# Twenty of 36 own-token projection blocks leave the projection window and run inside attention and the block merges, 96 columns wide

### Which function is being tuned?

```python
h = rmsnorm(h_res, norm1_g[l])
proj = h @ w_in[l]
(fq, fk, fv, f_logit, gq, gk, gv, b_logit, a_logit, gz, gate_logit) = jnp.split(proj, IN_SPLIT, axis=-1)
...
y_a = fox_attention(fq, fk, fv, log_f).reshape(B_, L, FOX_W) @ w_branch_a[l]
qkv = jax.nn.silu(causal_dwconv(jnp.concatenate([gq, gk, gv], axis=-1), gdn_conv_w[l]))
...
o_b = gated_delta_rule(gq, gk, gv, beta, g)       # needs the inverse of unit lower triangular chunks
o_b = rmsnorm(o_b, gdn_norm_g[l]).astype(x.dtype) * jax.nn.silu(gz.reshape(B_, L, GDN_HEADS, GDN_HEAD_DIM))
y_b = o_b.reshape(B_, L, GDN_W) @ w_branch_b[l]
gates = jax.nn.sigmoid(gate_logit).reshape(B_, L, N_BRANCH, D)
mixed = gates[:, :, 0] * y_a + gates[:, :, 1] * y_b
h_res = h_res + mixed @ w_out[l]
# then rmsnorm, w_up, a causal depthwise convolution, silu gate, w_down
```

### What was edited?

The first 16 own units (`fq`, `gq`, half of `z`) stay in the window, one after the first quarter of each kv unit from the second on. The other 20 are loaded behind the last kv unit. Twelve run in attention, three in step 1 and one in each of steps 2 to 10, and eight in the merges, one after each stage of two merges. Their groups use banks 6 and 7; the merges' results that lay in banks 4 to 7 move to 2 to 5. ScalarE takes groups 4 to 6 in attention and 7 and 8 after each half of the merges. The work of VectorE on `z` and on the gates moves from attention to steps 2, 4 and 6 of the recurrence. The own products all stream 96 columns, of which 66 or 70 are used; the input buffer is padded for this. The exponential for `q` is now held in the first gate's buffer. The branch weights (`a`, `b`) are loaded behind the late own units. The load and store of the solved blocks stand ahead of the load of late unit 10 (first half) and 14 (second half).

```diff
+EARLY_OWN = 16
+EARLY_GROUPS = EARLY_OWN // BANK_BLOCKS
+LATE_OWN = [("own", i) for i in range(EARLY_OWN, len(OWN_UNITS))]
+LATE_IN_HEAD = {1: 3}
+LATE_IN_HEAD.update({n: 1 for n in range(2, FOX_HEADS + 3)})
+HEAD_OWN = sum(LATE_IN_HEAD.values())
+HEAD_GROUPS = {2: EARLY_GROUPS, 6: EARLY_GROUPS + 1, 10: EARLY_GROUPS + 2}
...
-    own = [("own", i) for i in range(len(OWN_UNITS))]
+    own = [("own", i) for i in range(EARLY_OWN)]
...
-            if u and (q == 1 or (q == 3 and u % 2)):
+            if u and q == 1:
                 own_step()
...
-UNITS = [("kv" if s[0] == "split" else "own", s[1]) for s in STEPS if s[0] in ("split", "own")] + POST
+UNITS = [("kv" if s[0] == "split" else "own", s[1]) for s in STEPS if s[0] in ("split", "own")] + LATE_OWN + POST
...
-                if POST[2] in units:
+                if LATE_OWN[HEAD_OWN - 2] in units:
                     from_lanes(0)
-                if POST[RING] in units:
+                if LATE_OWN[HEAD_OWN + 2] in units:
                     from_lanes(1)
...
-            def own_products(out, unit, x, tiles, at=0):
-                for k in range(tiles):
-                    mm = nc.tensor.matmul(out, unit_tile(unit, at + k), x[:, k, :], start=(k == 0),
-                                          stop=(k == tiles - 1))
+            def own_products(out, unit, first):
+                for k in range(KD):
+                    at = k * Q_IN + first
+                    mm = nc.tensor.matmul(out, unit_tile(unit, k), h_own_flat[:, at:at + WIDE], start=(k == 0),
+                                          stop=(k == KD - 1))
                 return mm
...
-            pe.wait_ge(sem("own_taken"), OWN_GROUPS)
+            pe.wait_ge(sem("own_taken"), EARLY_GROUPS)
+            late = iter(LATE_OWN)
             for n in range(FOX_HEADS + 3):
                 if n < FOX_HEADS:
                     scores(n)
                 if n == 0:
                     aqk(0)
-                if n == 3:
-                    pe.wait_ge(SIDE_FREE, len(SIDE_STEPS))
+                for _ in range(LATE_IN_HEAD.get(n, 0)):
+                    own(next(late)[1])
                 if 0 <= n - 2 < FOX_HEADS:
                     turn_probs(n - 2)
...
                 for stage in (seen_by_second, merge_second, seen_by_third, merge_third):
                     for k in range(HALF_MERGES):
                         stage(half * HALF_MERGES + k)
+                    own(next(late)[1])
+            pe.wait_ge(sem("own_taken"), OWN_GROUPS)
...
-                elif n == 2:
-                    dve.wait_ge(sem("own_taken"), OWN_GROUPS)
-                    nc.vector.scalar_tensor_tensor(z[:], z[:], 1.0, o_raw[:], ALU.add, ALU.mult
-                                                   ).then_inc(sem("z_woven"), 1)
-                elif n in (4, 6):
-                    g = gate[n // 2 - 2]
-                    nc.vector.tensor_scalar(g[:], g[:], 0.5, 0.5, ALU.mult, ALU.add).then_inc(sem("gates"), 1)
...
+                if n == 2:
+                    dve.wait_ge(sem("own_taken"), OWN_GROUPS)
+                    nc.vector.scalar_tensor_tensor(z[:], z[:], 1.0, o_raw[:], ALU.add, ALU.mult
+                                                   ).then_inc(sem("z_woven"), 1)
+                elif n in (4, 6):
+                    g = gate[n // 2 - 2]
+                    nc.vector.tensor_scalar(g[:], g[:], 0.5, 0.5, ALU.mult, ALU.add).then_inc(sem("gates"), 1)
```

More of the change, by code:

```diff
@@ L151, in window_schedule @@
                 steps += early.get(u, [])
-            if q == 0 and u == FIRST_FK + 1:
+            if q == 0 and u == 3 * BANK_BLOCKS + 1:
                 steps.append(("q_silu", 0))
@@ L249, in build_trunk @@
         ring = sb(ctx, "ring", [P, RING, UNIT])
-        h_own = sb(ctx, "h_own", [P, KD, Q_IN])
+        h_own_flat = sb(ctx, "h_own", [P, KD * Q_IN + WIDE - OWN])
         gate = [sb(ctx, f"gate{s}", [P, KD, OWN]) for s in range(2)]
@@ L267, in build_trunk @@
             q_g = sb(mixing, "q_g", [P, HEADS, OWN])
-            e_own = q_in[:, :, 0:OWN]
+            e_own = gate[0]
             decay_own = sb(mixing, "decay_own", [T, HEADS, OWN])
@@ L349, in blocks_of @@
             return buf[:, 0:n * w].rearrange("p (j t) -> p j t", t=w)
+        h_own = blocks_of(h_own_flat, KD, Q_IN)
         own_sq, fox_o = blocks_of(own_sq_flat, HEADS), blocks_of(fox_o_flat, FOX_BLOCKS)
@@ L420, in wait_low, with own_bank @@
                 engine.wait_ge(sem("w_lo_mlp"), ON_VECTOR.index(m) + 1)
+        def own_bank(group):
+            return (4 if group < EARLY_GROUPS else 6) + group % 2
         def input_low(engine, ops, k):
@@ L668, in own @@
                     pe.wait_ge(sem("own_taken"), group - 1)
+                if group == EARLY_GROUPS and j == 0:
+                    pe.wait_ge(SIDE_FREE, len(SIDE_STEPS))
                 wait_loaded(pe, ("own", i))
+                if i == 0:
+                    pe.wait_ge(sem("ones"), 1)
                 wide = OWN_UNITS[i][0] == "gq"
                 w = Q_IN if wide else OWN
-                own_products(ps[:, 4 + group % 2, j * w:(j + 1) * w], ("own", i), h_own[:, :, Q_IN - w:], KD
-                             ).then_inc(UNIT_USED, 1)
+                own_products(ps[:, own_bank(group), j * w:j * w + WIDE], ("own", i), Q_IN - w).then_inc(UNIT_USED, 1)
             def k_sum(i):
@@ L855, in merge_second @@
                                      start=True, stop=True)
-                    mm = nc.tensor.matmul(ps[B1, 4 + n % 2, at], x_t_blocks[B1, half, q, :], merge_mx[B1, n % 2, at],
+                    mm = nc.tensor.matmul(ps[B1, 2 + n % 2, at], x_t_blocks[B1, half, q, :], merge_mx[B1, n % 2, at],
                                           start=True, stop=True)
@@ L865, in seen_by_third @@
                     bank, at = divmod(i, MERGE // 2)
-                    mm = nc.tensor.matmul(ps[B2, 6 + bank, at * 2 * TB:(at + 1) * 2 * TB], m_t[B01, half, c, j, B2],
+                    mm = nc.tensor.matmul(ps[B2, 4 + bank, at * 2 * TB:(at + 1) * 2 * TB], m_t[B01, half, c, j, B2],
                                           inv[B01, half, q, :], start=True, stop=True)
@@ L1171, in own_take @@
                 w = Q_IN if what == "gq" else OWN
-                src = ps[:, 4 + group % 2, 0:BANK_BLOCKS * w]
+                src = ps[:, own_bank(group), 0:BANK_BLOCKS * w]
                 if what in ("fq", "gq"):
@@ L1178, in own_take @@
                 else:
+                    if what == "ga":
+                        act.wait_ge(sem("q_g"), 1)
                     mm = nc.scalar.activation(flat(gate[what == "gb"][:, blocks, :]), src, ACT.Tanh, scale=0.5)
@@ L1271, in _ @@
                     take_turned(n - 2)
+                if n in HEAD_GROUPS:
+                    own_take(HEAD_GROUPS[n])
             act.wait_ge(sem("weighed"), FOX_HEADS)
@@ L1290, in _ @@
                                              ).then_inc(sem("merged"), 1)
+                own_take(EARLY_GROUPS + 3 + half)
             for n, (c, half) in enumerate(CHAINS):
@@ L1365, in _ @@
             nc.vector.memset(own_sq_flat[:, HEADS * OWN:], 0.0)
+            nc.vector.memset(h_own_flat[:, KD * Q_IN:], 0.0)
             nc.vector.memset(fox_o_flat[:, FOX_BLOCKS * OWN:], 0.0)
@@ L1604, in aqk @@
                                         ).then_inc(sem("a_t"), 1)
-                nc.vector.tensor_tensor(q_g[:], q[:], e_own, ALU.mult).then_inc(sem("q_g"), 1)
+                nc.vector.tensor_tensor(q_g[:], q[:], e_own[:], ALU.mult).then_inc(sem("q_g"), 1)
                 dve.wait_ge(sem("a_t"), 1)
@@ L1677, in _ @@
                     nc.vector.tensor_scalar(inv[B1, half, MERGES[n][1], B0],
-                                            ps[B1, 4 + n % 2, 0:MERGE * TB].rearrange("p (q t) -> p q t", t=TB),
+                                            ps[B1, 2 + n % 2, 0:MERGE * TB].rearrange("p (q t) -> p q t", t=TB),
                                             -1.0, None, ALU.mult).then_inc(sem("x_second"), 1)
@@ L1684, in _ @@
                     nc.vector.tensor_copy(merge_mx[B2, n % 2, :].rearrange("p (b w) -> p b w", b=2),
-                                          ps[B2, 6:8, 0:MERGE * TB]).then_inc(sem("mx_third"), 1)
+                                          ps[B2, 4:6, 0:MERGE * TB]).then_inc(sem("mx_third"), 1)
             def take_block(n, which):
```

### What did one profiled run look like?

The page is one execution under the profiler, slowest core; times in us unless marked ns, Lnnn a source line. Parts: engine busy times, 40 slices in busy tenths (PEclk is TensorE's granted clock), DMA queues, the critical chain, the costliest instruction groups (busy, mean ns, idle before and its releaser), DMA issues.

```text
span 572.5 us, 9614 instructions; the slowest of 8 cores (568.3 to 572.5 us)
## 1 busy us (share of the span) xinstructions
PE 505.6 (88%) x3900; PEld 447.2 (78%) x3900; DVE 372.4 (65%) x650; ACT 223.7 (39%) x365; POOL 197.4 (34%) x141
## 2 busy tenths in 40 slices
PE   0399999999999999999579898999989988878986
PEld 0299999999999999989558788999989644444543
DVE  3853884473176545679966442798414499999995
ACT  4555425242542442530113421111230677656651
POOL 1742312213113122248860020000031486556674
PEclk9999999999999999999777855899898999888989
DMA  8905333633333534344000643000697999866300
GB/s 232 310 2 165 128 118 107 203 115 124 121 122 104 172 99 129 104 109 148 11 19 22 191 132 131 18 2 1 199 330 266 334 330 317 297 241 230 138 1 18
DMA packets 32160, 83.59 MB, mean 146 GB/s; under 512 B 12067, under 2 KB 12067, under 8 KB 32117
## 3 DMA queue, kind: packets, MB, share of 16 engines
q1 hardware_dynamic: 26072, 80.55, 42.5%
q10 hardware_dynamic: 5693, 1.15, 1.1%
q0 software_dynamic: 352, 1.28, 0.7%
HBM read 81.62 MB, written 1.36 MB: 145 GB/s over the span
## 4 chain that ended last, share of the span: by engine, by line
PE 57%; DVE 32%; issue 4%; DMA 3%; ACT 3%; ACTq 0%; SPq 0%; DVEq 0%; POOLq 0%
PE ps L609 19%; PE ps L661 8%; DVE mlp_lo L490 7%; PE ps L962 7%; DVE ff_conv L1810 4%; DVE ff_u_lo L1830 3%; DVE tanh_out L457 3%; DVE conv_out L461 2%; PE ps L893 2%; PE ps L917 2%; PE ps L866 2%; PE ps L875 2%; PE ps L619 2%; PE ps L928 2%; DVE ff_conv L1807 2%
## 5 line engine op out<-in xcount | busy, mean ns | idle before, releaser
L564 POOL TENSOR_TENSOR w_lo<-ring,w_hi 128x1024 fp32r<-128x1024 f32 x24 | 58.1, 2422 | 149.0 <-ACT w_hi L1054 148.9
L609 PE MATMUL ps<-h_hi,w_hi 128*128 128x268 f32 (+1 forms) x384 | 83.7, 300 | 1.4 <-POOL w_lo L564 1.4
L609 PE MATMUL ps<-h_lo,w_hi 128*128 128x268 f32 (+1 forms) x384 | 79.8, 290 | 0.0
L609 PE MATMUL ps<-h_hi,w_lo 128*128 128x268 f32 (+1 forms) x384 | 79.8, 290 | 0.0
L661 PE MATMUL ps<-h_own,ring 128*128 128x66 f32 (+1 forms) x576 | 68.1, 272 | 0.0
L661 PEld LDWEIGHTS ps<-h_own,ring 128*128 128x128 f32 x576 | 67.5, 192 | 0.0
L609 PEld LDWEIGHTS ps<-h_hi,w_hi 128*128 128x128 f32 x384 | 61.7, 193 | 2.3 <-POOL w_lo L564 1.5
L609 PEld LDWEIGHTS ps<-h_lo,w_hi 128*128 128x128 f32 x384 | 61.2, 192 | 0.0
L609 PEld LDWEIGHTS ps<-h_hi,w_lo 128*128 128x128 f32 x384 | 61.2, 193 | 0.0
L490 POOL TENSOR_TENSOR mlp_lo<-ring,mlp_hi 128x1024 fp32r<-128x1024 f32 x10 | 25.3, 2535 | 101.2 <-ACT mlp_hi L1321 101.2
L1497 DVE SCALAR_TENSOR_TENSOR conv_out<-ps,prm,conv_out 128x528 f32<-128x528 f32 x48 | 36.6, 763 | 19.0 <-ACT conv_out L1114 18.0
(11 more groups left out here) (279 smaller groups left out, 1068.2 us busy)
## 6 DMA issues: line engine op xcount, KB each, us to landing
ring<-in_w_units SPq DMA_DIRECT2D x86, 512.0 KB, 5.0
late<-in_w_units SPq DMA_DIRECT2D x8, 2048.0 KB, 10.3
m_mem<-in_w_units SPq DMA_DIRECT2D x4, 2048.0 KB, 9.5
v_mem<-in_w_units SPq DMA_DIRECT2D x4, 1536.0 KB, 9.7
x_in<-in_x_t SPq DMA_DIRECT2D x4, 528.0 KB, 7.9
x_t_blocks<-tri_solved SPq DMA_DIRECT2D x6, 96.0 KB, 3.9
sel_raw<-in_selects POOLq DMA_DIRECT2D x1, 512.0 KB, 10.2
small_raw<-in_w_small SPq DMA_DIRECT2D x1, 384.0 KB, 11.0
```

The source lines that it names most:

```text
L564: nc.gpsimd.tensor_tensor(w_lo[:, u % 2, :], ring[:, slot, :], w_hi[:, u % 2, :].bitcast(F32), ALU.subtract).then_inc(sem("w_lo"), 1)
L609: mm = nc.tensor.matmul(out[:, half, :], a(s, k), x[:, k, HALO - halo + half * HL:HALO + (half + 1) * HL], start=start and n == 0, stop=st ...
```

### How long did it take before?

| | |
|---|---|
| time, median of 3 runs | 574.31 us (572.41 to 576.31) |
| the profiled execution: time | 574.51 us |
| its span on the slowest core (core 4) | 572.5 us; all cores 568.3 to 572.5 |
| TensorE matmul busy | 505.6 us, 88% |
| VectorE / ScalarE / GpSimd busy | 372.4 / 223.7 / 197.4 us |
| mean granted TensorE clock, by core | 0.927 to 0.938 of full speed |
| own products (L661), 576 records | first at 43.1 us, last at 277.7 us |
| stages on core 4, roughly | window to 285 us, attention to 323, merges to 358, recurrence to 403, branch and output products to 440, MLP to the end |

### Faster or slower?

The kernel now needs 4.8% more time.

| | before | after |
|---|---|---|
| time, median | 575.31 us (4 runs; 574.31 without the disturbed one) | 601.86 us (4 runs, 599.7 to 602.49) |
| ratio after / before | | 1.0475, 95% interval 1.044 to 1.0511 |
| span of the profiled execution, slowest core | 572.5 us (core 4) | 600.6 us (core 7) |
| all cores | 568.3 to 572.5 us | 593.5 to 600.6 us |
| mean granted clock, by core | 0.927 to 0.938 | 0.906 to 0.928 |

The change makes the kernel 4.75% slower. One of the four executions of the kernel before (615.37 us) was disturbed and is left out of the ratio.

The account below looks back on a forecast made before the run. TensorE was taken to bound the window until about 251 us; -24 (window) + 12 (attention) + 5 (merges) + 1 (recurrence) = -6 us gave 568 us, 8 times in 10 between 559 and 581.

Parts of the forecast that it names:

- with a clock of about 0.8: Merges: eight blocks among them raise the clock from 0.53 to about 0.8, some 40 us with waits against 35, 5 more.
- the strongest way to the other side: Merges: clock stays 0.53 despite full blocks, stage grows by 26 us instead of 5; kernel 589 us, or about 580.
- 14 x 1.73 = 24.2 us come off the path: Window: 16 own blocks instead of 30 run before the solves, each 1.73 us of TensorE, so 24.2 us are saved.
- 46 us of TensorE work at full clock and 4 of idle time: Attention: twelve blocks add 20.8 us, fill softmax waits and hold the clock near 1.0; 12 us given back against 38.
- The width: Own products: streaming 96 columns for 66 should cost nothing, as the loads of the weights set the pace.
- The small terms: Recurrence: VectorE's work on z and gates adds about 1 us; the solves' stretch was given nothing.

### Why was the prediction wrong?

The prediction was 568 us, faster by 1%, from -24 us in the window, +12 in attention, +5 in the merges and +1 in the recurrence. Measured were 601.86 us, slower by 4.75%.

**The main cause: eight own blocks stand one by one between the merges, where TensorE runs at 1.2 GHz.** Of the sum, the step that failed most is the merges' "with a clock of about 0.8", 5 us more for the stage: it assumed that full-size blocks, standing singly, lift the clock of the merges. They didn't, but for one short moment on one core: the merges' clock was 0.52 before and 0.52 after, a block took 3.66 us there against 1.76 in attention, and the stage grew from 34.0 to 62.1 us, by 28.1 us where 5 were forecast. With the same eight blocks in the window again the kernel took 580.69 us. With them in one run between the two halves of the merges it took 584.14 us: the clock was at 0.55 in the run's first 5.5 us and full behind them, so that eight blocks took 16.9 us and the stage 46.4. The forecast did name this outcome as the strongest way to the other side (the clock stays at 0.53 and the stage grows by 26 us), and 28.1 came; it held the other course for likelier.

The Trainium skill, in "TensorE: Matmul & The Clock Gate", section "What's actually happening", says that "the default state is throttled, and activity releases the throttle". By that rule the run of eight lifts the clock, and the trace agrees (0.55, then 1.00). By the same page, section "HAM oscillation — how this bites in real kernels", it is idle stretches of TensorE, waits for data, that bring the clock down again. The merges differ from both: TensorE is busy for 59.33 of 62.1 us there, with no long wait, and the mean clock is 0.52 all the same, so a busy TensorE is not enough here. The products that TensorE runs there are small, as three lines of the kernel before show (in the merges, and last in attention; part of the array, then the operand that is streamed):

```profile
L866 PE MATMUL ps<-inv,m_mem 64*24 64x64 f32 x96 | 10.9, 310 | 2.3 <-DVE state L1684 2.3
L875 PE MATMUL ps<-x_t_blocks,state 24*64 24x24 f32 x96 | 10.6, 276 | 0.0
...
L785 PE MATMUL ps<-fk,fq_head 128*66 128x264 f32 x32 | 12.8, 489 | 4.9 <-DVE fq_head L1618 3.5 <-ACT prob L1256 1.4
```

They stream 24, 32 or 64 columns, where attention's stream 66 to 264. Whether that is the reason for the low clock is not shown: no run changed it alone.

**The window gave back 13.0 us where 24.2 were forecast.** The step "14 x 1.73 = 24.2 us come off the path" held only while TensorE alone set the pace. The start of the high-part cast of a kv unit on ScalarE marks how far the window is. Counted from one, the solves begin with the 22nd unit. The casts of the 14th and the 22nd, in the timeline of ScalarE, before and after (start us, us, line, operation):

```profile
149.60 1.05 ACT L1054 CAST w_hi<-ring 128x1024 fp32r<-128x1024 f32 x1
...
237.98 1.05 ACT L1054 CAST w_hi<-ring 128x1024 fp32r<-128x1024 f32 x1
```

```profile
138.89 1.05 ACT L1076 CAST w_hi<-ring 128x1024 fp32r<-128x1024 f32 x1
...
224.69 1.05 ACT L1076 CAST w_hi<-ring 128x1024 fp32r<-128x1024 f32 x1
```

The 14th comes 10.7 us earlier, with 11 own blocks done instead of 17: 6 x 1.73 = 10.4 us, the full gain. The 22nd comes 13.3 us earlier, with 16 done instead of 29: the next seven blocks, 12.1 us of TensorE work, brought 2.6. From the 14th unit on the side steps go back and forth between TensorE, VectorE and ScalarE, and TensorE, idle for 3.6 us between 110 us and the solves before, is idle for 13.4 us after. This stretch shrinks little, whatever own work is taken out of it: from the 14th cast to the 22nd it took 88.4 us with twelve own blocks in it, 85.8 us with five, 84.2 us with seven (in the run with eight blocks back in the window), and 83.2 us with one product in eight left of the five. In the last of these, with seven eighths of the window's 16 blocks left out, some 22 us of work, the solves began 11.8 us earlier than in the changed kernel, and 9.1 of these came ahead of the 14th unit. The prediction took a TensorE that was busy all the time (100% of the last 15 us before the solves, 97% from 110 us on) as a bound for any amount of work taken away; it is one only until the next chain is reached, and nothing in a busy share says how near that is.

**Attention came near its forecast, but in part by luck.** Forecast were 46 us of TensorE work at full clock and 4 of idle time, 12 us more than the 38 before. On the slowest cores it was 11.0 us more: 48.6 us busy at a clock of 0.96 (0.80 before) and 0.5 us idle. That the twelve blocks fill the waits and hold the clock up is borne out; the work was 2.6 us longer than forecast and the idle time 3.5 us shorter, and the two misses cancel. The 38 us of before were no common length either: core 4 was busy in them for 32.3 us at a clock of 0.80, where core 0 of the same execution needed 29.1 us at 0.88. On the other seven cores attention took 33.5 to 35.8 us before, and on all eight 48.7 to 49.6 us after, so the usual growth was about 15 us.

**The width** was forecast to cost nothing and cost next to nothing: 1.76 against 1.73 us a block at full clock, and with 66 columns put back alone the changed kernel took 602.02 us. The forecast's reason, that weight loads set the pace, agrees with rows in which they are busy for 11.26 of 11.35 us of own blocks at full clock, in the run of eight between the halves of the merges; no run changed the loads alone. **The small terms** can't be told from the differences between cores: the recurrence is 0.6 us longer where 1 was forecast, and what stands behind it 2.5 us, but from the recurrence's start to the end the cores took 214.1 to 217.8 us before and 211.1 to 218.0 us after. The solves gave back 1.1 us where nothing was forecast.

Had the eight blocks in the merges run at full clock, they would have cost 14 us less, by 8 x (3.66 - 1.76) = 15.2 less the 1.0 by which the first was cheaper; that gives an estimate of about 588 us, still 2% slower. The twelve blocks in attention alone are a loss too (580.69 us against 574.55 of the kernel before beside it), since they cost 12 us there on the slowest core and give 5 in the window. Both halves of the trade fail, the merges' far worse.

### What carries over to other kernels?

Before work is moved into gaps, price it at the clock of the place it goes to: a block of 1.76 us was one of 3.66 us among small products, and TensorE's busy share of 90% and more there said nothing of it. Work that had to stand in such a stretch was better put in one run than spread through it (46.4 us against 62.1 for the same work). And what leaves a stretch bound by one engine is worth its time only down to the next chain: six blocks brought 10.7 us here and the next seven 2.6, so take out the work first, as a test, and see where the stretch stops shrinking. And a stage is best read on more than one core: the slowest core of the kernel before spent 38.1 us in attention, most of the others about 34.

### What did the runs show of the hardware?

- TensorE's granted clock had a mean of 0.52 through 62 us in which it was busy for 59 us, seven full-size blocks of 3.66 us among them. One core of the changed kernel (core 5) shows that the same lone block, in the same place, costs what the clock of the moment makes it cost. Its chain in the merges:

```profile
323.45 1.96 PE ps L677 x16
...
327.04 1.95 PE ps L677 x16
...
334.02 3.65 PE ps L677 x16
...
355.63 3.66 PE ps L677 x16
359.29 1.46 PE ps L886 x24
```

  There the clock was still up from attention for the first two blocks; the third took 3.65 us. Later the clock came back once, right behind a single block of 3.66 us: in the stretch of 2.71 us from 359.29 on it is 1.00, and a piece of 24 records took 1.46 us; by the next block, again of 3.66 us, it had gone. So a single block can be followed by the full clock, though it happened once on this core and on none of the other seven. (In the run with seven eighths of the window's own blocks left out it happened on one core of eight, whose merges took 57.7 us.) That core's merges took 55.2 us and its span was 593.5 us, against 62.1 and 600.6 us on the slowest core, where the clock was up on entry too but fell during the first block (2.64 us).
- In the changed kernel the clock came back at the start of the recurrence, whose first products stream 128 columns. Its first groups of sixteen and eight records took 3.87 and 1.71 us, the next group of eight 0.91 us, and the clock of the whole stretch was 0.94.
- Own blocks in one run ahead of the merges need their weights as fast as TensorE takes them: on six of eight cores TensorE waited in such a run for weights, for 0.8 to 4.2 us in all, and on core 5 it ran through in 14.5 us with the DMA engines busy for 0.96 of the time. The longest wait, 4.2 us, was followed by 6 us at a clock of 0.54.
